# Gate blocks of a decoder layer by seven half-size products

### What is the reference?

```python
def rms_norm(x, g):
    xf = x.astype(jnp.float32)
    y = xf * lax.rsqrt(jnp.mean(xf * xf, axis=-1, keepdims=True) + EPS)
    return (y * g.astype(jnp.float32)).astype(x.dtype)

h = x
xn = rms_norm(h, norm1_g[layer])
(nsa_q, ..., mla_kr, gate_nsa, gate_mla) = _split_columns(xn @ w_in[layer], IN_SPLITS)
...
merged = jax.nn.sigmoid(gate_nsa) * y_nsa + jax.nn.sigmoid(gate_mla) * y_mla
h = h + merged @ w_out[layer]
h = h + peer_ffn(rms_norm(h, norm2_g[layer]), ...)
return rms_norm(h, norm_f_g)
```

### Which lines change?

A block of two token tiles by 512 columns was eight products of a token half by a weight half with 256 columns (two token tiles, two inner halves, two column halves). It becomes seven such products, made of sums of halves as in Strassen's scheme in Winograd's form. GpSimd forms the sums of token halves once (`xsum`) and those of weight halves for each chunk (`wsum`, in part in place). TensorE then runs 7 x 4 matmuls of 256 columns for each chunk, 112 in all, 40 of them before the units and 72 beside them. ScalarE copies the first product of each chunk, VectorE adds the other six into `gt`, and the tanh follows from `gt`. The buffers of the weight sums lie in `x_sb`, so the tokens are loaded a second time before the residual needs them. The declarations of semaphores are left out of the diff.

```diff
@@ -62,7 +62,7 @@
 MLA_W = 416
 CHUNKS = [(C_CQ, MLA_W), (C_KCMP, 512), (C_KWIN, 280), (0, 512)] + [(C_GN + 512 * c, 512) for c in range(4)]
-CHUNK_UNITS = (2, 7, 10, 14, 16, 18, 20, 22)
+CHUNK_UNITS = (2, 7, 10, 14)
 class Steps:
@@ -152,6 +152,9 @@
         gfb = view(xT, 0, 1024)
         oTv = view(oT, 0, 8, 256)
         win = [view(region_q, 4096 * b, 4096) for b in range(2)]
+        xsum1, xsum2 = view(dn_spare, 0, 4, P), view(dn_spare, 512, 4, P)
+        wsum1, wsum2 = view(x_sb, 0, 4, 256), view(x_sb, 1024, 4, 256)
         def chunk(c):
             return win[c % 2][:, 0:8 * CHUNKS[c][1]].rearrange("p (k n) -> p k n", k=KC)
@@ -219,6 +222,7 @@
         qm = in_b(8, 256).rearrange("p (j e) n -> p j e n", e=2)
         vml = in_b(2, 512)
         VBD = in_b(512)
+        xsum4 = in_b(4, P)
         nsag = sb("nsag", 48)
         kcT = sb("kcT", 32)
         biasC = sb("biasC", 256)
...
@@ -316,18 +323,37 @@
         HALVES = (slice(0, HD), slice(HD, P))
-        GATE_MM = 4 * NT * KC
-        GATE_HID, GATE_CMP, GATE_PRE = 11, 18, 20
+        PARTS = 7
+        FACTORS = 4
+        GATE_MM = 4 * PARTS * FACTORS
+        GATE_HID, GATE_CMP, GATE_PRE = 22, 36, 40
         def gate_upto(n):
             return min(GATE_MM, GATE_PRE + (GATE_MM - GATE_PRE) * (n + 1) // (len(UNITS) + 1))
-        def gate_tanh(act, v):
-            c, t = v // 2, v % 2
-            act.wait_ge(a_mm, 14 + v + 1)
-            act.activation(gt[:, t, 512 * c:512 * (c + 1)], banks[6 + v % 2][:, :], ACT.Tanh, scale=0.5).then_inc(a_cp, 1)
+        def x_part(t, kh):
+            return xTv[:, 4 * kh:4 * kh + 4, t * P:(t + 1) * P]
+        def w_part(c, kh, nh):
+            return chunk(4 + c)[:, 4 * kh:4 * kh + 4, 256 * nh:256 * nh + 256]
+        def gate_part(c, t, nh):
+            return gt[:, t, 512 * c + 256 * nh:512 * c + 256 * nh + 256]
+        def product(q):
+            return banks[6 + q % 2][:, 0:256]
         def view_trig_in(v):
             return v[:, 3:5, :].rearrange("p c (t f) -> p c t f", t=2)
@@ -400,7 +426,10 @@
                         sp.dma_start(chunk(1)[:, :, 256 * half:256 * (half + 1)],
                                      w_in[:, c0 + 256 * half:c0 + 256 * (half + 1)].rearrange("(k p) n -> p k n", p=P)).then_inc(win1_in[half], 16)
                     return
-                sp.wait_ge(a_mm, CHUNK_UNITS[c - 2])
+                if c < 6:
+                    sp.wait_ge(a_mm, CHUNK_UNITS[c - 2])
+                else:
+                    sp.wait_ge(g_mm, PARTS * (c - 5))
                 if c != 3:
                     sp.dma_start(chunk(c), w_in[:, c0:c0 + n].rearrange("(k p) n -> p k n", p=P)).then_inc(win_in[c % 2], 16)
                     return
@@ -449,9 +478,11 @@
             sp.dma_start(wo[:, 0:6, :], out_rows[:, 0:6, :]).then_inc(wo_in, 16)
             sp.wait_ge(s_mm, len(UNITS))
             sp.dma_start(wo[:, 6:8, :], out_rows[:, 6:8, :]).then_inc(wo_late_in, 16)
+            sp.wait_ge(g_mm, 4 * PARTS)
+            for t in range(2):
+                sp.dma_start(xs[:, t, :], a["x"][tok_rows[t], :]).then_inc(x_back[t], 16)
             sp.wait_ge(ot_cp, 4)
-            sp.wait_ge(a_mm, CHUNK_UNITS[-1])
             query_columns = a["w_query"].rearrange("(k p) n -> p k n", p=P)
             sp.dma_start(wq[:, :, 0:512], query_columns[:, :, 0:512]).then_inc(wq01_in, 16)
             sp.dma_start(wq[:, :, 512:2048], query_columns[:, :, 512:2048]).then_inc(wq_in, 16)
@@ -538,6 +569,33 @@
             own.link(pool.affine_select(out=blkmask[:, :], in_=blkmask[:, :], compare_op=ALU.is_ge, fill=0.0, base=15,
                                         pattern=[[16, 8]], channel_multiplier=-1))
             pool.engine_nop().then_inc(mask_ready, 1)
+            def add(out_, in0, in1, op=ALU.add):
+                return pool.tensor_tensor(out=out_, in0=in0, in1=in1, op=op)
+            pool.wait_ge(xt_cp, 4)
+            add(xsum1, x_part(1, 0), x_part(1, 1)).then_inc(xsum_ready, 1)
+            pool.wait_ge(xsum_ready, 1)
+            add(xsum2, xsum1, x_part(0, 0), ALU.subtract).then_inc(xsum_ready, 1)
+            pool.wait_ge(xsum_ready, 2)
+            add(xsum4, x_part(0, 1), xsum2, ALU.subtract).then_inc(xsum_ready, 1)
+            pool.wait_ge(xn_ready, 2)
+            pool.wait_ge(xn_act, 2)
+            for c in range(4):
+                pool.wait_ge(win_in[c % 2], 16 * (2 + c // 2 - c % 2))
+                if c > 0:
+                    pool.wait_ge(g_mm, PARTS * c - 1)
+                add(wsum1, w_part(c, 0, 1), w_part(c, 0, 0), ALU.subtract).then_inc(wsum_ready, 1)
+                pool.wait_ge(wsum_ready, 4 * c + 1)
+                add(wsum2, w_part(c, 1, 1), wsum1, ALU.subtract).then_inc(wsum_ready, 1)
+                add(w_part(c, 0, 1), w_part(c, 1, 1), w_part(c, 0, 1), ALU.subtract).then_inc(wsum_ready, 1)
+                if c == 0:
+                    pool.wait_ge(a_mm, 14)
+                    add(x_part(1, 0), x_part(0, 0), x_part(1, 0), ALU.subtract).then_inc(xsum_ready, 1)
+                pool.wait_ge(wsum_ready, 4 * c + 2)
+                pool.wait_ge(g_mm, PARTS * c + 2)
+                add(w_part(c, 1, 0), w_part(c, 1, 0), wsum2, ALU.subtract).then_inc(wsum_ready, 1)
+                pool.wait_ge(wsum_ready, 4 * c + 4)
             def rstd_h(t):
@@ -695,9 +753,20 @@
                     copy(qm[rows, quad % 2::2, e, tok_rows[t]], src[rows, 0:2, :], mla_scale)
                     last = copy(km[rows, quad % 2::2, e, tok_rows[t]], bc(src[rows, 2, 0:1], [[0, 2], [1, P]]))
                 last.then_inc(pe_cp, 1)
+            def gate_copy(c):
+                act.wait_ge(g_mm, PARTS * c + 1)
+                copy(gate_part(c, 1, 0), product(PARTS * c)).then_inc(g_act, 1)
+            def gate_tanh(c):
+                for t in (1, 0):
+                    act.wait_ge(g_dve, 6 * c + 6 - t)
+                    block_ = gt[:, t, 512 * c:512 * (c + 1)]
+                    act.activation(block_, block_, ACT.Tanh, scale=0.5).then_inc(gate_ready, 1)
+            gate_copy(0)
             act.wait_ge(hid_u, 1)
             act.activation(cmpw[:, 2, :], cmpw[:, 1, :], ACT.Tanh, scale=GELU_S).then_inc(hid_t, 1)
-            gate_tanh(act, 0)
             act.wait_ge(kc_mm, 2)
             act.wait_ge(const_ready, 1)
             copy(kcT[0:HD, 0:16], banks[2][0:HD, 0:16])
@@ -705,9 +774,10 @@
             for t in range(2):
                 act.wait_ge(sc_max, t + 1)
                 act.activation(Sc[:, t * P:(t + 1) * P], Sc[:, t * P:(t + 1) * P], ACT.Exp).then_inc(sc_exp, 1)
-            gate_tanh(act, 1)
-            done = 2
+            gate_copy(1)
+            gate_tanh(0)
+            read, rest = PARTS + 1, 1
             for n, (kind, t, j) in enumerate(UNITS):
                 act.wait_ge(s_max, n + 1)
                 if n >= 2:
@@ -718,12 +788,15 @@
                     act.activation(P_sb[n % 2][:, e, 0:K], S_sb[n % 2][:, e, 0:K], ACT.Exp,
                                    bias=mxs[:, 4 * (n % 2) + 2 + e:4 * (n % 2) + 3 + e],
                                    accum_out=sums[:, at_sum:at_sum + 1]).then_inc(p_ready, 1)
-                while KC * (done + 1) <= gate_upto(n - 1):
-                    gate_tanh(act, done)
-                    done += 1
-            while done < 8:
-                gate_tanh(act, done)
-                done += 1
+                while FACTORS * (read + 1) <= gate_upto(n - 1):
+                    if read % PARTS == 0:
+                        gate_copy(read // PARTS)
+                    read += 1
+                if FACTORS * PARTS * (rest + 1) <= gate_upto(n - 2):
+                    gate_tanh(rest)
+                    rest += 1
+            assert read > 3 * PARTS and rest == 3
+            gate_tanh(3)
             for b in range(4):
                 act.wait_ge(ot_mm, b + 1)
@@ -944,16 +1017,38 @@
                 dve.wait_ge(j_mm, 6 + t)
                 dve.tensor_copy(vml[:, t, :], banks[b][:, :]).then_inc(j_dve, 1)
+            def gate_sum(q):
+                c, i = q // PARTS, q % PARTS
+                if i == 0:
+                    return
+                dve.wait_ge(g_mm, q + 1)
+                if i < 3:
+                    dve.wait_ge(g_act, c + 1)
+                else:
+                    dve.wait_ge(g_dve, 6 * c + i - 1)
+                if i == 5:
+                    both = gt[:, :, 512 * c + 256:512 * (c + 1)]
+                    dve.tensor_tensor(out=both, in0=bc(product(q), [[0, 2], [1, 256]]), in1=both, op=ALU.add).then_inc(g_dve, 1)
+                    return
+                to, other = {1: ((0, 0), (1, 0)), 2: ((0, 1), (1, 0)), 3: ((1, 1), (0, 1)), 4: ((1, 0), (1, 1)), 6: ((0, 1), (0, 1))}[i]
+                dve.tensor_tensor(out=gate_part(c, *to), in0=product(q), in1=gate_part(c, *other), op=ALU.add).then_inc(g_dve, 1)
+            gate_sum(1)
+            gate_sum(2)
             dve.wait_ge(hid_mm, 1)
             link(dve.tensor_copy(cmpw[:, 0, :], banks[5][:, 0:64]))
```

(50 more changed lines are left out.)

### What did one profiled run look like?

One profiled execution on the slowest core, in us unless ns is written; L12 is line 12 of the kernel. 1 busy time (PEld: TensorE's weight loads), 2 busy tenths in 40 slices (PEclk: granted clock), 3 DMA queues, 4 the chain that ended last, 5 costly groups with the idle time before them and its releaser, 6 DMA issues.

```text
span 896.0 us, 8508 instructions
## 1 busy us (share of the span) xinstructions
PE 774.5 (86%) x2408; PEld 386.7 (43%) x2408; DVE 543.7 (61%) x1457; ACT 170.0 (19%) x532; POOL 529.1 (59%) x641
## 2 busy tenths in 40 slices
PE   7999999999999788888878788888879787777785
PEld 5887456646554333243424243333424242222231
DVE  2431455416999666667667576676676666665435
ACT  1233233301132020204021120203020202012010
POOL 7720000003677777777777777767677767777760
PEclk9999999999999999999999999999999999999999
DMA  9765271174999999999999999999999999999993
GB/s 282 199 163 188 94 291 40 48 314 153 400 398 408 405 410 410 409 409 408 409 409 410 409 410 409 410 409 409 410 409 410 409 411 410 409 410 410 410 409 127
DMA packets 103446, 307.91 MB, mean 344 GB/s; under 512 B 22641, under 2 KB 27505, under 8 KB 103409
## 3 DMA queue, kind: packets, MB, share of 16 engines
q0 software_dynamic: 73792, 268.48, 75.4%
q1 hardware_dynamic: 24480, 38.87, 12.7%
q10 hardware_dynamic: 5136, 0.15, 0.4%
HBM read 305.88 MB, written 1.05 MB: 343 GB/s over the span
## 4 chain that ended last, share of the span: by engine, by line
DMA 38%; PE 31%; POOL 17%; issue 7%; DVE 6%; ACT 0%; POOLq 0%; DVEq 0%; ACTq 0%
PE bank L1350 25%; DMA region_w<-in_expert_up,chosen 23%; POOL region_w L557 13%; DMA gates<-in_expert_down,chosen 8%; PE xn_ps L1350 3%; DMA pool_bd<-in_expert_down,chosen 2%; POOL gates L557 2%; DMA gates<-in_expert_up,chosen 2%; PE bank L1353 2%; DMA dn_spare<-in_expert_down,chosen 2%; DMA region_w<-in_expert_down,chosen 2%; DVE gates L1245 1%; DVE region_w L1245 1%; POOL pool_bd L557 1%; POOL dn_spare L557 1%
## 5 line engine op out<-in xcount | busy, mean ns | idle before, releaser
L1350 PE MATMUL bank<-region_w,pool_bd 128*128 128x512 f32 (+2 forms) x1004 | 473.5, 599 | 106.1 <-DMA region_w<-in_expert_up,chosen 103.8
L1350 PEld LDWEIGHTS bank<-region_w,pool_bd 128*128 128x128 f32 x1004 | 173.8, 189 | 381.5 <-issue 303.3
L557 POOL DMA_INDIRECT region_w<-in_expert_up,chosen x250 | 237.2, 949 | 88.3 <-issue 56.9
L1245 DVE CUSTOM_DVE_ANT_0 region_w<-xn_ps,region_w 128x1024 f32<-128x1024 f32 x128 | 156.5, 1223 | 104.7 <-DMA region_w<-in_expert_down,chosen 104.7
L557 POOL DMA_INDIRECT region_w<-in_expert_down,chosen x128 | 120.9, 944 | 39.4 <-issue 32.0
L1245 DVE CUSTOM_DVE_ANT_0 gates<-xn_ps,gates 128x1024 f32<-128x1024 f32 x64 | 78.1, 1223 | 42.3 <-DMA gates<-in_expert_down,chosen 39.4
L791 ACT ACTIVATE pool_bd<-ident,pool_bd 128x128 f32<-128x128 f32 x250 | 79.5, 390 | 88.6 <-PE bank L1350 66.5
L545 POOL TENSOR_TENSOR stat<-stat 128x1 f32<-128x1 f32 x2 | 0.4, 202 | 157.3 <-ACT gates L742 157.3
L1350 PE MATMUL bank<-region_q,xT 128*128 128x512 f32 (+3 forms) x224 | 85.2, 514 | 0.0
L557 POOL DMA_INDIRECT gates<-in_expert_down,chosen x64 | 60.3, 943 | 23.6 <-issue 16.8
L626 ACT ACTIVATE pool_bd<-bank 128x256 f32<-128x256 f32 (+3 forms) x49 | 19.0, 388 | 270.0 <-PE bank L1350 245.9
(11 more groups left out here) (262 smaller groups left out, 696.5 us busy)
## 6 DMA issues: line engine op xcount, KB each, us to landing
region_q<-in_w_in SPq DMA_DIRECT2D x4, 2048.0 KB, 8.5
region_q<-in_w_query SPq DMA_DIRECT2D x1, 6144.0 KB, 22.7
region_w<-in_expert_up,chosen POOLq DMA_INDIRECT x250, 15.9
region_w<-in_w_out SPq DMA_DIRECT2D x1, 3072.0 KB, 20.9
region_q<-in_w_in SPq DMA_DIRECT2D x2, 1024.0 KB, 10.7
region_q<-in_w_in SPq DMA_DIRECT2D x16, 128.0 KB, 3.1
region_w<-in_wb_nsa SPq DMA_DIRECT2D x1, 2048.0 KB, 13.6
region_w<-in_wb_mla SPq DMA_DIRECT2D x1, 2048.0 KB, 12.9
```

The source lines that it names most:

```text
L557: pool.indirect_dma_start(out=row, out_offset=None, in_=table, in_offset=bass.IndirectOffsetOnAxis(ap=chosen[s % PICKS][:, k:k + 1], axis= ...
L1245: dve.tensor_tensor_reduce(out=row, in0=xn_ps[:, :], in1=row, scale=1.0, scalar=0.0, op0=ALU.mult, op1=ALU.add, accum_out=hdn[s % 2][:, k: ...
L1350: return pe.matmul(out_, lhsT, rhs, start=start, stop=stop)
```

### How long did it take before?

| | before |
|---|---|
| time, median of 3 | 894.85 us (894.58 to 895.0) |
| the profiled execution: its time | 898.09 us |
| its span | 896.0 us |
| TensorE matmul busy | 774.5 us (86%) |
| VectorE busy | 543.7 us (61%) |
| GpSimd busy | 529.1 us (59%) |
| ScalarE busy | 170.0 us (19%) |
| granted TensorE clock (1 is full) | 0.999 |

### What was expected?

The prediction took TensorE to bound the stage: 894.85 - 6.9 (shorter gate matmuls) + 0.5 (turn floor) + 3.2 (bank hand-over) + 0.7 (GpSimd stall) = 892.35 us; it predicted 892.3 us, between 888.7 and 896.3.

### What happened to the run time?

New time over old: 1.0122, so slower.

The changed kernel takes 905.94 us (median; 903.45 to 907.87) against 894.93 us of the kernel before: a ratio of 1.0122, with a 95% interval of 1.0106 to 1.0138. The forecast was 892.3 us. The profiled execution took 907.86 us, with a span of 906.0 us.

The account below looks back on a forecast made before the run.

Parts of the forecast that it names:

- 0.7 us of stall for the second chunk: Second chunk: two GpSimd operand sums, about 3.1 us each, precede the third product, leaving TensorE about 0.7 us of stall.
- The gross saving of 6.9 us: Beside the 24 attention units: 44 large gate matmuls (37.8 us) become 72 small ones (31.0 us), saving 6.9 us.
- 0.5 us off for turns that would be no shorter: Unit turns with only two small matmuls meet the same floor as with one large; 0.5 us of the saving lost.
- the other two: The forecast's added costs for bank emptying by VectorE sums, 3.2 us, and second-chunk stall for GpSimd's sums, 0.7 us.
- The hand-over of banks: VectorE sums emptying banks stand behind the row maxima; four products wait an estimated 0.8 us each, 3.2 us.
- GpSimd's own time: GpSimd's operand sums of 1,024 elements each would take about 3.1 us, from 1175 ns for 384.
- The way to the other side: VectorE with 18 more sums sets every turn's pace, each costing 0.42 us: about 896.5 us; chance of slower 0.17.

### Why was the prediction wrong?

**The main cause.** The change made the kernel 11.0 us slower because GpSimd's sums of weight halves hold up VectorE, before the 24 attention units and beside them. While such a sum runs (2.35 us for 128x1024), VectorE's copies, scalings and two-input operations from SBUF to SBUF do not finish before the sum does: the negation of the row maxima, 0.17 us by itself, lasted 2.24 and 2.30 us beside a sum, and the masking and scaling of the compressed scores 1.75 to 2.29 us instead of about 0.2 to 0.3. TensorE's long waits are for these, or for an instruction that stands behind one of them on VectorE. With the sixteen weight sums left out and all else kept, the kernel took 891.4 us, 14.5 us less than the changed kernel and 4.0 us less than the kernel before beside it. The Trainium skill says this on the page SBUF — State Buffer, section "Who interferes with whom": VectorE and GpSimd share a pair of ports as an exclusive lock for a whole instruction, and VectorE contends if it has two SBUF inputs while GpSimd reads, or runs in a two-port mode. The traces here agree (2.24 instead of 0.17 us beside a sum, and 0.42 us unchanged for instructions that read a bank); in which mode the negation runs, no run here shows.

**The step that failed.** The forecast treated GpSimd's sums only as a supplier: when they would be ready for TensorE, with 0.7 us of stall for the second chunk. It never asked what a running GpSimd instruction does to VectorE, so the hold stood in no term of its sum, and it cost 14.5 us. The 0.7 us came to nothing: between 55 and 189 us TensorE waited for no weight sum in the changed kernel's lists of waits; what it waited for was VectorE. The trace before already held the evidence, at a place that nobody waited for: copies of 256 elements from SBUF to SBUF that took 0.27 us at the least and 1.97 us at the most, the long ones beside fills of GpSimd's that last 1.94 us. VectorE's groups between 30 and 40 us, and GpSimd's timeline, in the kernel before:

```profile
L899 DVE COPY region_w<-region_w 128x256 f32<-128x256 f32 x4 | 3.2, 836 | 0.0
L901 DVE COPY region_w<-region_w 128x256 f32<-128x256 f32 x2 | 2.3, 1170 | 0.0
```

```profile
34.86 1.94 POOL L519 MEMSET pool_bd<- 128x2048 f32 x1
36.74 1.94 POOL L520 MEMSET region_w<- 128x2048 f32 x1
```

A mean of 0.84 us beside 0.42 us for a copy of the same size that reads a bank was the sign to follow.

**The gross saving of 6.9 us.** The forecast counted 144 matmul records of 0.215 us beside the units in place of 88 of 0.43 us, and took 0.5 us off for turns that would be no shorter. The count was sound, and only part of it could be kept, as the forecast had it. The change without its weight sums gained 3.4 us between the compressed products and the branch products (78.3 instead of 81.7 us) and 4.0 us in all, where the forecast had put 2.5 us. So 3.5 us of the 6.9 were not kept beside the units; 1.8 us of them are waits for gate sums, which leaves 1.7 us where the forecast had 0.5 us. That the kernel without its weight sums came within 1 us of the forecast (891.4 against 892.3) is thus partly luck: this term was too small, the other two too large.

**The hand-over of banks.** Four products were to wait 0.8 us each until VectorE's gate sums had emptied their bank, 3.2 us in all. Without the weight sums there were four such waits, but of 1.8 us together: little more than half the size. With VectorE's sums left out instead and GpSimd's kept, the changed kernel took 903.0 us, 2.9 us less.

**GpSimd's own time.** The estimate of 3.1 us for a sum of 1,024 elements was too long; it takes 2.35 us. The Trainium skill, GPSIMD Engine Reference, section "Elementwise — side-by-side cycle accounting", has 4,497 ns for 2,048 float32 elements, an estimate of 2.25 us for half; the trace agrees within 5%.

**The way to the other side.** The forecast named VectorE as the engine that could make the kernel slower, at 896.5 us, but by the work that it gets (18 more sums beside the units; by the program it is 17); it was the work that GpSimd gets. With all of VectorE's sums kept and GpSimd's weight sums left out, the kernel took 891.4 us.

**Why it came to 11 us.** The weight sums cost 14.5 us, and without them the change gained 4.0 us. In the loss two sizes add up. First TensorE's idle time: 3.08 us before the units in one piece, and beside them 4.3 us for the negation and 1.77 us for a gate sum behind a held addition. Then the clock. It was 1.00 before in every stretch of 10 us from 80 to 190 us; in the changed kernel it is 0.82 and 0.84 between 90 and 110 us and 0.83 to 0.92 between 150 and 180. With 3.3 us of filler matmuls in the idle time before the units, the clock stayed at 1.00 there and the eight records behind took 1.73 instead of 3.41 us. The later drops were not tried by themselves. In that same run, though, the clock did not fall behind the wait of 1.77 us beside the units, and the stretch beside the units took 85.1 instead of 87.7 us: about 2.6 us, an estimate from these two traces, and a part of the scatter of this kernel (903.45 to 907.87 us).

**What decides the cost of a sum.** The same number of GpSimd additions, put into the kernel before, cost only 3.2 us; in the trace they mostly met other instructions, but each was also shorter (1.89 us), so that run alone leaves open which of the two it was. With the changed kernel's own sums, and only the start of the eight beside the units moved behind VectorE's negation, the kernel took 897.1 us: the stretch beside the units fell from 87.7 to 78.7 us, the level without any weight sums. In the change the sums were released by the end of products on TensorE and then ran one behind the other; beside the units two of them happened to begin 0.13 and 0.06 us ahead of a negation, and a third while VectorE was about to close a group. The loss before the units was left as it was, and 1.5 us against the kernel before, measured again beside it, remain (ratio 1.0014, 1.0001 to 1.0026); no start of the second chunk's sums that avoids it was tried.

### What carries over to other kernels?

Work given to an idle GpSimd isn't free because the engine is idle: ask which VectorE copies, scalings and two-input operations on the critical path work on SBUF alone, since even one of two elements a partition can last as long as the GpSimd instruction that it meets. Look in the profile for an SBUF-to-SBUF instruction whose mean is far over its least, with GpSimd busy at the time. If the work has to be there, release it behind the critical VectorE instruction and make it end before the next one; and count what an idle TensorE loses afterwards at half clock, too.

### What did the runs show of the hardware that was not expected?

- A VectorE instruction of 128x2 elements was held for 2.30 us by a GpSimd addition, while an addition with one input from a bank and one from SBUF (0.42 us), a reduction from SBUF (0.29 us) and a reciprocal from SBUF to SBUF (0.18 us, at 150.45 us in the changed kernel) kept their time beside such a one.
- A GpSimd instruction that only fills memory (1.94 us) held copies on VectorE too, up to 1.97 us.
- GpSimd's addition of 128x1024 took 2.35 us with two inputs and 1.89 us with one buffer as both.
- TensorE's granted clock went to its lower level, 1.2 GHz, after idle times of 3.08, 2.06 and 1.77 us in the changed kernel, though the engine had been busy but for single waits of at most 0.43 us in the 10 us before each of them. After one of 1.73 us in the same execution, and after one of 1.77 us in the run with the filler, it stayed at 1.00; what decides it these runs do not show.
